# Long convolution: its forward transforms in three rounded passes, with x moved to DRAM for that stage

## The diff under test

The tables and the turned inputs are split into rounded high and low parts, and `z_spectrum` makes each of its products in three passes on them.

- The turned tiles: ScalarE writes the rounded part Z_HI (over `sq`, which a float32r tensor `z_parts` overlays). A new step of VectorE, `z_low`, subtracts it from the PSUM tile and writes Z_LO. It is `z_low` that now releases the PSUM tiles. It stands at the end of steps 8, 11, 15 and 19 of VectorE's list.
- The tables: at step 2 ScalarE rounds FWDC and FWDS into TAB_HI, two copies of 1024 columns; before its split for step 6 GpSimd subtracts them into TAB_LO.
- Z_LO and TAB_HI lie where X lies. So GpSimd's queue stores X to DRAM (`kept`, 2 MB) at u = 3 of the filter stage, and fetches it ahead of its split for step 26, when the last spectrum is done. ScalarE waits for the store before it writes TAB_HI; VectorE waits for the fetch before `z_rest(7)`, ahead of the last update of X.

```diff
--- before.py
+++ after.py
@@ -77,9 +77,13 @@
         def sem(name):
             return ctx.enter_context(nc.semaphore(name))
 
+        with nc.sbuf_tensor("x_parts", [P, KT * L], F32R) as x_parts:
+            pass
         X = sb("X", KT * L)[:, :].rearrange("p (k t) -> p k t", k=KT)
         mats = sb("mats", len(MATS) * P)
         cols = sb("cols", NCOLS)
+        with nc.sbuf_tensor("z_parts", [P, 4 * L], F32R) as z_parts:
+            pass
         sq = sb("sq", 4 * L)
         rms = sb("rms", L)
         scr = sb("scr", 4 * L)
@@ -104,6 +108,7 @@
         ctx.enter_context(nc.sbuf_tensor("rest", [P, KT * L + SLOTS * PANEL + BIG], F32))
         H = Hb[:, :].rearrange("p (k t) -> p k t", k=KT)
         psum = ctx.enter_context(nc.psum_tensor("psum", [P, 8, 512], F32))
+        kept = nc.dram_tensor("kept", [P, KT, L], F32, kind="Internal").ap()
         spec = nc.dram_tensor("spec", [2, 2, 2, P, 2048], F32, kind="Internal").ap()
 
         def mat(n):
@@ -121,7 +126,7 @@
             "consts_in", "x_in0", "x_in1", "x_in2", "x_in3", "ssm_in", "sq_ready", "sq_used", "h_ready", "x_ready",
             "dve_step", "act_step", "pool_step", "ssm_par_act", "ba_ready", "pw_ready", "hid_one", "d_in", "ada_in0",
             "ada_in1", "w_hi", "w_lo", "w_read", "h_raw", "yt_hi", "h_hi", "h_lo", "gate_hi", "ada_step",
-            "ada_sums", "masks_ready", "ca_ready", "bbz_ready", "x_states", "k_diag", "t_zero", "t_in", "t_in_pool",
+            "ada_sums", "masks_ready", "ca_ready", "bbz_ready", "x_states", "k_diag", "t_zero", "x_kept", "x_back", "tab_hi", "tab_lo", "zt_hi", "t_in", "t_in_pool",
             "conv_base", "silu_ready", "ln_ready", "sp_raw", "cum_done", "s_lat",
             "rn_ready", "ctx_ready", "lat_scaled", "x_normed", "sq_sum",
             "ks_hi", "ks_both", "qs_hi", "qs_both", "qs_last",
@@ -385,7 +390,9 @@
         Z0 = bigv(0, 4096).rearrange("p (k t) -> p k t", k=KT)
         Z1 = bigv(4096, 4096).rearrange("p (k t) -> p k t", k=KT)
         Z2 = bigv(8192, 4096).rearrange("p (k t) -> p k t", k=KT)
-        ZT = sq[:, :].rearrange("p (s n) -> p s n", s=4)
+        Z_HI = z_parts[:, :].rearrange("p (s n) -> p s n", s=4)
+        Z_LO = x_parts[:, 0:4 * L].rearrange("p (s n) -> p s n", s=4)
+        TAB_HI = [x_parts[:, 4 * L + i * 1024:4 * L + (i + 1) * 1024].rearrange("p (s k) -> p s k", s=4) for i in range(2)]
 
         YW = bigv(12288, 4096).rearrange("p (f a n) -> p f a n", f=2, a=4)
         DFT = bigv(16384, 4096)
@@ -393,6 +400,8 @@
         FWDS = DFT[:, 1024:2048].rearrange("p (s k) -> p s k", s=4)
         INVC = DFT[:, 2048:3072].rearrange("p (f t) -> p f t", f=2)
         INVS = DFT[:, 3072:4096].rearrange("p (f t) -> p f t", f=2)
+        TAB_LO = [f_lo[:, 16384 - FT * L + i * 1024:16384 - FT * L + (i + 1) * 1024].rearrange("p (s k) -> p s k", s=4)
+                  for i in range(2)]
         SPEC = bigv(20480, 2048)
         CS = scr[:, :].rearrange("p (a n) -> p a n", a=2)
         PD = bigv(26624, 2048)
@@ -1126,14 +1135,18 @@
 
             def z_spectrum(o_, hf, f):
                 u = 4 * o_ + 2 * hf + f
-                for a, (tab, par) in enumerate(((FWDC, 0), (FWDC, 1), (FWDS, 0), (FWDS, 1))):
-                    key = ("sp", u, a)
+                if u == 0:
+                    pe.wait_ge(S["tab_lo"], 2)
+                for a in range(4):
+                    key, i_, par = ("sp", u, a), a // 2, a % 2
                     o = take(pe, key)
                     for t in range(2):
                         if f == 0 and a in (0, 1):
                             pe.wait_ge(*free(("zt", o_, hf, 2 * par + t)))
-                        i = pe.matmul(o, tab[:, 2 * par + t, f * P:(f + 1) * P],
-                                      ZT[:, 2 * par + t, :], start=t == 0, stop=t == 1)
+                        hi, lo = (v[i_][:, 2 * par + t, f * P:(f + 1) * P] for v in (TAB_HI, TAB_LO))
+                        pe.matmul(o, hi, Z_HI[:, 2 * par + t, :], start=t == 0, stop=False)
+                        pe.matmul(o, lo, Z_HI[:, 2 * par + t, :], start=False, stop=False)
+                        i = pe.matmul(o, hi, Z_LO[:, 2 * par + t, :], start=False, stop=t == 1)
                     fills(i, key)
 
             def z_back(o_, hf):
@@ -1665,7 +1678,8 @@
                 if 2 * o_ + hf:
                     act.wait_ge(*full(("sp", 4 * o_ + 2 * hf - 1, 3)))
                 for t in range(4):
-                    evac(("zt", o_, hf, t), ZT[:, t, :])
+                    act.wait_ge(*full(("zt", o_, hf, t)))
+                    act.activation(Z_HI[:, t, :], ps(("zt", o_, hf, t)), ACT.Copy).then_inc(S["zt_hi"], 1)
 
             def z_odd(u):
                 if u:
@@ -1689,6 +1703,12 @@
             for n in range(32):
                 w, t = n // 8, n % 8
                 split_hi(n0 + n + 2)
+                if n == 2:
+                    act.wait_ge(S["x_kept"], 16)
+                    act.wait_ge(S["h_raw"], KT)
+                    for i in range(2):
+                        act.activation(TAB_HI[i], DFT[:, i * 1024:(i + 1) * 1024].rearrange("p (s k) -> p s k", s=4),
+                                       ACT.Copy).then_inc(S["tab_hi"], 1)
                 if w < 3:
                     act.wait_ge(*full((f"z{w}", t)))
                     act.activation((Z0, Z1, Z2)[w][:, t, :], ps((f"z{w}", t)), ACT.Identity,
@@ -1891,6 +1911,8 @@
 
             for u in range(4):
                 if u == 3:
+                    pool.wait_ge(S["x_ready"], 40)
+                    pool.dma_start(kept[:, :, :], X[:, :, :]).then_inc(S["x_kept"], 16)
                     split_lo(HALVES_AT["hy"])
                     split_lo(HALVES_AT["hy"] + 1)
                 if u >= 2:
@@ -1906,6 +1928,15 @@
                 pool.wait_ge(S["abs_used"], 4 * u + 4)
                 pool.sem_inc(S["abs_sum"], 1)
             for n in range(HALVES_AT["hy"] + 2, HALVES_AT["end"]):
+                if n == HALVES_AT["hy"] + 6:
+                    pool.wait_ge(*full(("fs", 3, 1, 3)))
+                    for i in range(2):
+                        pool.wait_ge(S["tab_hi"], i + 1)
+                        pool.tensor_tensor(TAB_LO[i], DFT[:, i * 1024:(i + 1) * 1024].rearrange("p (s k) -> p s k", s=4),
+                                           TAB_HI[i].bitcast(F32), ALU.subtract).then_inc(S["tab_lo"], 1)
+                if n == HALVES_AT["hy"] + 26:
+                    pool.wait_ge(*full(("sp", 7, 3)))
+                    pool.dma_start(X[:, :, :], kept[:, :, :]).then_inc(S["x_back"], 16)
                 split_lo(n)
 
 
@@ -2633,6 +2664,14 @@
                     x, y = (ps(k), ops[1][0]) if ops[1][1] else (ops[1][0], ps(k))
                     frees(TT(cs[:, i, 1, :], x, y, ALU.subtract), k)
 
+            def z_low(i):
+
+                o_, hf = TURN_AT[i]
+                for t in range(4):
+                    key = ("zt", o_, hf, t)
+                    dve.wait_ge(S["zt_hi"], 4 * (2 * o_ + hf) + t + 1)
+                    frees(TT(Z_LO[:, t, :], ps(key), Z_HI[:, t, :].bitcast(F32), ALU.subtract), key)
+
             def z_products(u):
 
                 C, Sn = CS[:, 0, :], CS[:, 1, :]
@@ -2717,7 +2756,10 @@
                     z_sums(SPECTRUM_AT[n - 1], after)
                 if n in SPECTRUM_AT:
                     z_fold(SPECTRUM_AT[n])
+                if n in TURN_AT:
+                    z_low(n)
             z_rest(6)
+            dve.wait_ge(S["x_back"], 16)
             z_rest(7)
             add_x("wo3", lambda m: adac(1, 2, m), squares="final2")
             norm("final2", lambda k: col("final2", k), lambda k: X[:, k, :], sig="out_done")
```

## The computation

```python
def long_conv(u, k_f, skip):
    L = u.shape[1]
    uf = _f32(u)
    y = jnp.fft.irfft(jnp.fft.rfft(uf, n=2 * L, axis=1) * k_f, n=2 * L, axis=1)[:, :L]
    return (y + uf * _f32(skip)).astype(u.dtype)

def hyena_mixer(h, w_in, ...):
    p = h @ w_in
    u = short_conv(p[..., :(HY_ORDER + 1) * HY_WIDTH], conv_w, conv_b)
    gate = p[..., (HY_ORDER + 1) * HY_WIDTH:]
    parts = jnp.split(u, HY_ORDER + 1, axis=-1)
    k_f = hyena_filters(...)
    z = parts[0]
    for o in range(HY_ORDER):
        z = parts[o + 1] * long_conv(z, k_f[:, o], skip[o])
    return (z * jax.nn.silu(gate)) @ w_out
```

## Baseline

| | us |
|---|---|
| median of 3 runs | 2115.62 |
| the runs | 2114.93, 2115.62, 2134.98 |
| the profiled execution | 2114.09 |
| its span (first to last instruction) | 2112.3 |

### One profiled run, no edit

One profiled execution on the slowest core, in us unless ns is written; L12 is line 12 of the kernel. 1 busy time (PEld: TensorE's weight loads), 2 busy tenths in 40 slices (PEclk: granted clock), 3 DMA queues, 4 the chain that ended last, 5 costly groups with the idle time before them and its releaser, 6 DMA issues.

```text
span 2112.3 us, 27497 instructions
## 1 busy us (share of the span) xinstructions
PE 2044.9 (97%) x10708; PEld 1595.3 (76%) x10708; DVE 1392.3 (66%) x2365; ACT 812.4 (38%) x1182; POOL 776.4 (37%) x470
## 2 busy tenths in 40 slices
PE   7949999999999999999999999999999999999998
PEld 6847888888887777788888886576877647777786
DVE  8573389996657268678887245348775873477754
ACT  3414333333225268433333322256664432322222
POOL 6713455655545541244444441133001322311232
PEclk9979999999999999999999999999999999999999
DMA  5042334443444441134443332113002214122221
GB/s 193 2 46 80 101 130 145 144 143 104 136 127 125 107 103 23 43 120 149 144 146 117 110 117 80 60 56 82 2 21 81 81 80 169 60 80 80 110 72 68
DMA packets 58144, 202.64 MB, mean 96 GB/s; under 512 B 10649, under 2 KB 11849, under 8 KB 54335
## 3 DMA queue, kind: packets, MB, share of 16 engines
q1 hardware_dynamic: 40464, 157.25, 23.2%
q0 software_dynamic: 13824, 42.47, 6.7%
q10 hardware_dynamic: 3728, 1.18, 0.4%
HBM read 179.37 MB, written 10.49 MB: 90 GB/s over the span
## 4 chain that ended last, share of the span: by engine, by line
PE 88%; DVE 5%; ACT 3%; issue 1%; ACTq 1%; POOL 1%; DMA 1%; SPq 0%; DVEq 0%; POOLq 0%
PE psum L713 15%; PE psum L718 15%; PE psum L714 15%; PE psum L762 3%; PE psum L764 3%; PE psum L763 3%; PE psum L1150 3%; PE psum L1108 3%; PE psum L1135 2%; PE psum L1034 2%; PE psum L1012 2%; PE psum L1002 2%; PE psum L600 2%; PE psum L908 2%; PE psum L1085 1%
## 5 line engine op out<-in xcount | busy, mean ns | idle before, releaser
L1777 POOL TENSOR_TENSOR w_lo<-raw,w_hi 128x1024 fp32r<-128x1024 f32 (+1 forms) x224 | 563.0, 2514 | 820.0 <-ACT w_hi L1270 819.9
L1270 ACT ACTIVATE w_hi<-raw 128x1024 fp32r<-128x1024 f32 (+1 forms) x224 | 233.9, 1045 | 821.9 <-PE psum L718 637.1
L713 PE MATMUL psum<-h_hi,w_hi 128*128 128x512 f32 x800 | 319.3, 399 | 1.5 <-ACT h_hi L1375 1.0
L714 PE MATMUL psum<-h_hi,w_lo 128*128 128x512 f32 x800 | 311.8, 390 | 0.0
L718 PE MATMUL psum<-h_lo,w_hi 128*128 128x512 f32 x800 | 197.9, 389 | 0.0
L713 PE MATMUL psum<-f_lo,w_hi 128*128 128x512 f32 x480 | 189.7, 395 | 1.7 <-POOL w_lo L1777 1.7
L714 PE MATMUL psum<-f_lo,w_lo 128*128 128x512 f32 x480 | 187.3, 390 | 0.0
L713 PEld LDWEIGHTS psum<-h_hi,w_hi 128*128 128x128 f32 x800 | 150.2, 188 | 38.5 <-ACT h_hi L1375 3.3
L714 PEld LDWEIGHTS psum<-h_hi,w_lo 128*128 128x128 f32 x800 | 150.3, 188 | 32.2 <-issue 2.2
L718 PEld LDWEIGHTS psum<-h_lo,w_hi 128*128 128x128 f32 x800 | 150.2, 188 | 31.3
L762 PE MATMUL psum<-f_hi,w_hi 128*128 128x512 f32 x352 | 138.1, 392 | 0.4
(11 more groups left out here) (464 smaller groups left out, 4076.9 us busy)
## 6 DMA issues: line engine op xcount, KB each, us to landing
raw<-in_ffn_w_up SPq DMA_DIRECT2D x88, 512.0 KB, 3.7
raw<-in_ffn_w_down SPq DMA_DIRECT2D x32, 512.0 KB, 3.6
raw<-in_hy_in SPq DMA_DIRECT2D x32, 512.0 KB, 5.7
ffn_buf<-in_ada_w POOLq DMA_DIRECT2D x28, 512.0 KB, 5.1
sq<-in_ada_w POOLq DMA_DIRECT2D x20, 512.0 KB, 5.1
raw<-in_ssm_w_glu SPq DMA_DIRECT2D x16, 512.0 KB, 3.7
spec<-big SPq DMA_DIRECT2D x8, 1024.0 KB, 3.8
big<-spec SPq DMA_DIRECT2D x8, 1024.0 KB, 4.8
```

What stands on the lines that cost most here:

```text
L713: pe.matmul(o, hi[:, k, :], h_of(k), start=k == 0, stop=False)
L714: pe.matmul(o, lo[:, k, :], h_of(k), start=False, stop=False)
L1270: act.activation(w_parts(n)[0], raw[:, (n % 4) * HALF:(n % 4) * HALF + w], ACT.Copy).then_inc(S["w_hi"], 1)
L1777: pool.tensor_tensor(lo, raw[:, (n % 4) * HALF:(n % 4) * HALF + w], hi.bitcast(F32), ALU.subtract) \
```

## Measured

The kernel now needs 1.0% more time.

The changed kernel takes 2138.14 us (median of 13 executions, 2135.74 to 2140.45); the kernel before, on the same chips, 2115.33 (13 executions, 2112.38 to 2134.98). It is 22.8 us slower between the medians, and the ratio of the times is 1.0104, interval 1.0093 to 1.0114; 2139 was forecast. Now and then an execution of the kernel before, or of a variant, takes some 16 us more than the others (the 2134.98 here): that hardly moves a median, but a ratio can come out up to 0.001 (2 us) off the ratio of the medians by it.

What follows compares the result with a forecast made beforehand. TensorE, busy 97% of the span, was taken as the bound, with VectorE right behind. Late z_low net of shorter calls (+16.8) and clock (+7.5) add 24.3 us to 2114.09: 2138.4, forecast 2139, range 2126 to 2148.

Steps and rivals of the forecast that it cites:

- The gain per call: Each of eight z_spectrum calls: 24 rounded matmuls at 0.2267 us take 5.44 us instead of 6.88, gaining 1.44 us.
- Rival (c): Rounded matmuls outside a tile run at float32's 0.43 us, +3.4 us per call, some 2165 to 2175 us; chance 0.02.
- The first turn: Turn at step 8: z_low runs 1813.5 to 1816.0, before the spectrum starts at 1817.14; hidden, 1.1 us to spare.
- The second turn's wait: Turn at step 11: its last 4 transposes wait for VectorE's fold(1), growing from 0.8 to about 2.2 us.
- The stands: TensorE waits for late z_low before spectra 2, 4 and 6: 9.05, then 8.9 us each; with clock loss, chance 0.72.
- a bound: If L2662's 3.37 us slowness beside GpSimd's subtraction didn't recur, each wait for z_low would be 2.2 us shorter, 6.5 in all.
- The clock: Clock falls to half in each of three waits for z_low, about 5.3 us at half: 2.5 us lost each, +7.5 us.
- rival (a): Waits for z_low before three spectra come, but the clock costs little or nothing: 2131 to 2132 us; chance 0.10.
- What was to cost nothing: X's store and fetch, table rounding and GpSimd's two table subtractions lie under other work; cost 0 to 0.4 us.
- The sum: Whole kernel: 16.8 + 7.5 = 24.3 us slower, from 2114.09 to 2138.4 us profiled; 2139 forecast.
- Its last line: Profiled execution at 2138.4 us, the median of the runs 1.5 above it, stated as 2139.
- Rival (b): VectorE reaches z_low within the tile and the turn, so it isn't late: 2102.6 us, 2104 by the median; chance 0.09.

Runs made afterwards that it cites:

- the shifted kernel before: Kernel before, with only the second to fourth turns and their spectra and backs (except the last back) moved one step later: 2117.51 us, ratio 1.0006.

## Review

### Why the forecast held, step by step

**The gain per call: 1.44 forecast, 1.29 measured.** The call takes 5.59 us, not 5.44: 24 matmuls 0.233 apart, against the 0.2267 read from a tile. The tile as a ruler was 3% too short. Over eight calls 10.3 us instead of 11.5. Rival (c), rounded matmuls at float32's price, is out: 0.43 us apart they are only at half clock.

**The first turn** is hidden, as forecast: `z_low` runs from 1814.73 to 1817.2, the call begins at 1818.43.

**The second turn's wait: 2.2 forecast, 2.32 measured.** That its last transposes hang on a fold which moves by only one gain held too; with the old passes the wait is 0.96.

**The stands: 9.05, 8.9 and 8.9 forecast; 6.92, 8.93 and 8.92 measured.** Place and mechanism are as told: `z_low` first or absent, and they are gone (2108.17, 2107.89); in the middle, and they are as short as VectorE's order says. The first one was too large by 2.1 us, and this is the step that failed in size: L2662 (now L2701) was taken as slow at all three places, because it had overlapped GpSimd's split before, and at the first place it took 1.22 us: there it was the split that was held. The forecast had this as a bound, 2.2 us for each stand.

**The clock: 3 falls of 2.5 us forecast; three falls, 6.8 us measured.** From the first stand's end (1857.18) to the next turn (1901.08) it is 43.90 us, where two calls shorter by 1.29 would make 43.91 - 2.58 = 41.33 at full clock: 2.57 us lost. In the same way 1.65 behind the second, and 2.61 from the third to spectrum 7. In each the matmuls were 0.43 us apart, as worked out. The forecast took 5.3 us at half behind each stand; they were 5.9, 3.7 and 6.0. That this is a cost of its own is shown by filling the stands: 5.4 us came back between the medians, all of it in the profiled stage. It left 2132.8, where rival (a), stands without clock loss, had 2131 to 2132.

**What was to cost nothing** cost nothing for the x copy (2115.58 with it alone; landing after 6.6 and 10.9 us, where 13.4 was reckoned with), and 0.24 us for the tables' low parts: GpSimd's two subtractions, 4.76 us, push the split for tile 6, whose first weight load stood for 0.38 us (the tile came 5.67 us after the one before, not 5.44). Forecast 0 to 0.4.

**The sum.** In the profiled execution: the stage began 1.1 us later than before (1767.95 and 1766.88), + 0.2 for tile 6, - 10.3 for eight calls, + 1.4 in the second turn, + 24.8 in the stands, + 6.8 by the clock = 24.0, beside 23.8 in the spans and 22.8 between the medians. The forecast had 24.3. Where the 1.1 us come from was not settled; the clock differs in code that the change doesn't touch (0.50 from 167 to 173 us and from 638 to 641 in the changed kernel, 1.00 before). The forecast was that near partly because a gain and a stand, both taken too large (by 1.2 and 2.1 us), offset each other. Its last line has a slip as well: 2138.4 + 1.5 is 2139.9, not 2139.

**Rival (b)**, `z_low` in time, was given 2102.6 to 2104. The variants that make it true take 2108. It left out what a prompt `z_low` doesn't cure: the second turn's longer wait (1.4), the clock behind it (1.6, in some executions; see below), and the smaller gain per call (1.2).

### What to carry to other kernels

A new operation on a helper engine has two prices, its work and its place. Where the engine runs in order and something long is ahead of it, in its own step or owed from the step before, the bound engine pays for the place, here 24.8 us for 10 us of work. Compute the release time through that engine's real backlog, not through the step it is written in. And count a stand of the matmul engine at more than its length, as the work behind it may run at half clock: here 6.8 us on top of 24.8.

### What the runs showed of the hardware that wasn't expected

**The clock fell behind a 2.3 us wait.** The forecast looked for falls only behind stands longer than the 3.4 us of the earlier trace rows. In the variants with `z_low` first, in the middle, and absent, and in the one with filled stands, the second turn's wait of 2.32 to 2.34 us, behind 12 transposes of 128 columns, was followed by some 3.4 us at half clock. Windows of the variant without `z_low`, whose turn resumed at 1845.40:

```profile
1840.00:1845.00 5.00, 3.26 (x21) 2.75 (x19) 4.56 (x8) 3.07 (x5) 1.93 (x1) 1.00 0.77 306
1846.00:1849.00 3.00, 3.00 (x9) 2.41 (x8) 2.96 (x4) 0.60 (x1) 0.00 (x0) 0.50 0.00 0
1850.00:1853.00 3.00, 3.00 (x15) 2.47 (x14) 3.00 (x4) 0.00 (x0) 0.00 (x0) 1.00 0.00 0
```

In the changed kernel and with `z_low` inside the sums the same wait was followed by full clock (its window from 1846 to 1850 above), and so were waits of 0.60 and 0.96 us, those of 1.86 us ahead of a spectrum and the 2.58 us in the shifted kernel before. Why it falls in four profiles and not in two, with the same instructions around it, was not settled. It isn't particular to this place: a fall that begins between 637 and 641 us stands in five of the 13 profiles (0.50 from 638 to 641 in the changed kernel, 1.00 from 639 to 641 before), in code that is the same in all. Behind the turn it costs about 3.4 x (1 - 0.2267/0.427) = 1.6 us. So the `z_low`-first variant should gain 10.3 - 1.4 - 0.2 = 8.7 us without this fall and 7.1 with it; between the medians on its chip it gains 8.2.

The Trainium skill, "TensorE: Matmul & The Clock Gate" (Part 1), says that how busy the array has lately been sets its clock, which can be half or full and nothing between. The 0.50 and 1.00 of the windows agree; no run here shows what tells the two outcomes of the same wait apart.

**The clock can also stay down in busy work.** The profiled execution of the `z_low`-first variant took 2124.07 us, 16 over its median. In the filter stage the clock fell at about 1669.4, and from 1660 to there TensorE had been idle only once, for 0.72 us. The first of these windows, TensorE busy throughout on matmuls of 65 rows among others, is at half; in the second the clock had come back:

```profile
1671.00:1702.00 31.00, 31.00 (x58) 13.46 (x58) 16.36 (x23) 9.59 (x16) 6.27 (x6) 0.50 0.09 36
1704.00:1760.00 56.00, 56.00 (x143) 25.72 (x142) 41.07 (x68) 20.41 (x34) 15.65 (x13) 1.00 0.27 113
```

Some 34 us at half are about 16 us of loss, the size by which the odd execution of other variants is longer. Those weren't profiled, but where their mean granted clock is on record it is low as well: 0.981 to 0.983 in the five of them (2128.82, 2130.83, 2131.47 and 2133.12 us, and the 2124.07 here), against 0.988 to 0.992 in the others of the same kernels. Over 2120 us, 0.008 less is about 34 us at half clock. Where in the kernel those lost it is not known.

**Either side can lose between VectorE and GpSimd.** In the first stand's chain GpSimd's split started 0.44 us after L2697 and took 6.54 us instead of 2.40: it ended 2.2 us after the last of VectorE's operations with two SBUF inputs. That reads as if it was held through five of them in a row, while each of those ran at its usual 0.68 to 1.22. In the second it started 0.58 us after L2697, took 2.83, and L2701 was the one held, 3.36 us. In the kernel before, 0.43 us after the same operation, it was L2662. Two starts a hundredth of a microsecond apart had opposite outcomes, and 2.2 us of TensorE's time hung on it; what decides isn't in the trace.

The Trainium skill, "SBUF — State Buffer", on the shared port pair, says that the lock is held for one instruction and that the one that starts first gets it. The 3.36 us of L2701 agree; the 6.54 us don't fit a lock that is open again after each instruction.
